# Chunk stage of a hybrid decoder step: decays spread over the partitions by transfers from DRAM, and the mask moved from the exponent to the scores

### What is the reference?

```python
def chunked_scan(q, k, v, log_a, s0):
    ...
    cum = jnp.cumsum(split(log_a.astype(jnp.float32)), axis=2)
    seg = cum[:, :, :, None] - cum[:, :, None, :]
    decay = jnp.exp(jnp.where(causal, seg, -jnp.inf))
    scores = jnp.einsum('bzign,bzjgn->bzijg', q, k)
    y_intra = jnp.einsum('bzijgr,bzjgrp->bzigrp', scores[..., None] * decay, v)
    to_end = jnp.exp(cum[:, :, -1:] - cum)
    chunk_states = jnp.einsum('bzjgn,bzjgrp->bzgrnp', k, v * to_end[..., None])
    chunk_decay = jnp.exp(cum[:, :, -1])
    ...
    y_inter = jnp.einsum('bzign,bzgrnp->bzigrp', q, s_in) * jnp.exp(cum)[..., None]
```

### What does the change do?

The cumulated decays are written to DRAM once a layer, all four kinds of rows beside them. Per chunk, SyncE's queue reads a group's four rows back into all 128 partitions (`cum_bc`, in free space of `hT`), and GpSimd's queue reads the 16 heads' rows (`crow`) instead of copying them. `decays` is gone from PE. ScalarE forms `dec` as exp(-relu(tok - cum)): the ramp keeps the exponent from being positive, and `keep` (1 where the mask is 0, else 0) on the scores replaces the mask. The rest is the same values in another order. VectorE multiplies the scores by `keep` where ScalarE copied them. Matmuls for the new states are moved ahead of `outputs(2)`.

```diff
...
         C = sb("C", [128, NCST])
-        mask = ctx.enter_context(nc.sbuf_tensor("mask", [128, 2, 128], mybir.dt.bfloat16))
+        keep = sb("keep", [128, 128])
         col = sb("col", [128, NCOL])
...
         chunk_out = hT_flat[:, 6 * T:6 * T + KT * 128]
+        cum_bc = hT_flat[:, 0:4 * 4 * CH].rearrange("p (q r j) -> p q r j", q=4, r=4)
+        row_vals = [nc.dram_tensor(f"row_vals{l}", (H_SSD, 4, SEQ), F32, kind="Internal").ap() for l in range(DEPTH)]
+        cum_vals = [nc.dram_tensor(f"cum_vals{l}", (NCH, H_SSD, CH), F32, kind="Internal").ap() for l in range(DEPTH)]
+        cum_rows = [v.rearrange("c (q r) j -> (c q) (r j)", r=4) for v in cum_vals]
         sample_in = [chunk_in[0], AR[:, 40 * T + KT * 128:40 * T + 2 * KT * 128]]
...
                         load_unit(G_IN + g, s)
+                    if g == 0:
+                        sp.wait_ge(cum_out, 16 * (l + 1))
+                        for c in range(NCH):
+                            for q in range(4):
+                                if c > 0:
+                                    sp.wait_ge(ck_dec, 4 * (l * NCH + c - 1) + q + 1)
+                                    sp.wait_ge(ck_ec, 4 * (l * NCH + c - 1) + q + 1)
+                                sp.dma_start(cum_bc[:, q, :, :].rearrange("p r j -> p (r j)"),
+                                             cum_rows[l][4 * c + q:4 * c + q + 1, :].to_broadcast([128, 4 * CH])).then_inc(ld_cum[q], 16)
                 with sp.Fori(1, 4) as g:
...
+                pool.dma_start(row_vals[l], rows_kept[0:H_SSD, :, 0:SEQ]).then_inc(rows_out, 16)
+                pool.dma_start(cum_vals[l].rearrange("c h j -> h c j"), rows_kept[0:H_SSD, R_CUM, 0:SEQ].rearrange("p (c j) -> p c j", j=CH)).then_inc(cum_out, 16)
                 for n in range(RING):
...
                 pool.wait_ge(ck_0, l + 1)
+                pool.wait_ge(rows_out, 16 * (l + 1))
                 apart(pool)
...
                 for c in range(NCH):
-                    pool.wait_ge(ck_seg, 4 * (l * NCH + c) + 1)
-                    rows = hT[0:H_SSD, 0:4, 0:SEQ].rearrange("p i (c j) -> p i c j", j=CH)
-                    pool.tensor_copy(crow[0:H_SSD, :, :], rows[:, :, c, :]).then_inc(ck_r, 1)
+                    if c > 0:
+                        pool.wait_ge(ck_t, l * NCH + c)
+                    pool.dma_start(crow[0:H_SSD, :, :], row_vals[l][:, :, c * CH:(c + 1) * CH]).then_inc(ck_r, 16)
                     for i in range(TURN_SAMPLE + max(2 * c - 1, 0), TURN_SAMPLE + 2 * c + 1):
...
                     pe.wait_ge(ck_x, 2 * it + 2)
-                    pe.wait_ge(ck_r, it + 1)
+                    pe.wait_ge(ck_r, 16 * it + 16)
                     pe.wait_ge(ck_ye, 2 * it + 1)
...
                     for i in range(3):
-                        last = pe.transpose(PS[:, 7, i * H_SSD:(i + 1) * H_SSD], crow[0:H_SSD, R_NCUM + i, :], C[0:H_SSD, K_ID:K_ID + H_SSD])
+                        last = pe.transpose(PS[:, 7, i * H_SSD:(i + 1) * H_SSD], crow[0:H_SSD, (R_CUM, R_DT, R_TE)[i], :], C[0:H_SSD, K_ID:K_ID + H_SSD])
                     last.then_inc(ck_t, 1)
...
-                    def decays(q):
...
-                        if q == 0:
-                            pe.wait_ge(ck_tok, 4 * it + 1)
-                            pe.wait_ge(ck_atok, 2 * it + 1)
-                        elif q == 1:
-                            pe.wait_ge(ck_mr, 2 * it + 1)
-                            pe.wait_ge(ck_tok, 4 * it + 4)
-                        else:
-                            pe.wait_ge(ck_exp, 20 * it + 5 * (q - 1))
-                        seg, cum = 7 - q % 2, 2 + q % 2
-                        mm(PS[:, seg, :], mask[:, 0, :], mask[:, 1:2, :].to_broadcast([128, 4, CH]),
-                           start=True, stop=False, skip_group_check=True)
-                        for r in range(4):
-                            h = 4 * q + r
-                            pick = C[0:H_SSD, K_ID + h:K_ID + h + 1].to_broadcast([H_SSD, CH])
-                            o = slice(r * CH, (r + 1) * CH)
-                            mm(PS[:, seg, o], pick, crow[0:H_SSD, 0, :], start=False, stop=(r == 3), skip_group_check=True)
-                            last = mm(PS[:, cum, o], pick, crow[0:H_SSD, 0, :], start=True, stop=True)
-                        last.then_inc(ck_seg, 1)
...
-                    decays(0)
-                    decays(1)
                     pe.wait_ge(ck_atok, 2 * it + 2)
...
                     outputs(0)
-                    decays(2)
                     outputs(1)
-                    decays(3)
-                    outputs(2)
                     pe.wait_ge(ck_sc, it + 1)
                     mm(PS[:, 5, :], btok[:, 0, :], vend[:, 0:8, :], start=True, stop=True)
+                    pe.wait_ge(ck_atok, 2 * it + 1)
+                    mm(PS[:, 2, :], btok[:, 1, :], vend[:, 8:16, :], start=True, stop=True)
+                    outputs(2)
                     outputs(3)
-                    pe.wait_ge(ck_exp, 20 * it + 20)
-                    mm(PS[:, 2, :], btok[:, 1, :], vend[:, 8:16, :], start=True, stop=True)
+                    pe.wait_ge(ck_tok, 4 * it + 4)
                     for h in range(H_RET):
...
                     A(xc[:, 12:24, :], Pc[:, KV:KV + 12, c, :], ACT.Copy).then_inc(ck_x, 1)
...
+                    def from_start(q):
+                        act.wait_ge(ld_cum[q], 16 * it + 16)
+                        A(ec[:, q % 2, :, :].rearrange("p a b -> p (a b)"), cum_bc[:, q, :, :].rearrange("p a b -> p (a b)"), ACT.Exp).then_inc(ck_ec, 1)
...
+                    def between(q):
+                        for r in range(4):
+                            h = 4 * q + r
+                            own.mark(A(dec[:, q % 2, r, :], cum_bc[:, q, r, :], ACT.Relu, scale=-1.0, bias=tok[:, 0, h:h + 1]))
+                        own.settle()
+                        A(dec[:, q % 2, :, :], dec[:, q % 2, :, :], ACT.Exp, scale=-1.0).then_inc(ck_dec, 1)
...
+                    own.restart()
+                    act.wait_ge(ck_0, l + 1)
+                    apart(act)
+                    from_start(0)
                     act.wait_ge(ck_t, it + 1)
...
                     A(vtok.rearrange("p a b -> p (a b)"), PS[:, 4, :], ACT.Copy).then_inc(ck_atok, 1)
-                    act.wait_ge(ck_s, it + 1)
-                    act.wait_ge(ck_m, 12 * it + 1)
-                    A(sc.rearrange("p a b -> p (a b)"), PS[:, 5, 0:2 * CH], ACT.Copy).then_inc(ck_sc, 1)
+                    from_start(1)
                     act.wait_ge(ck_tok, 4 * it + 1)
                     for q in range(4):
-                        act.wait_ge(ck_seg, 4 * it + q + 1 + 1)
                         if q >= 2:
...
                             act.wait_ge(ck_m, 12 * it + 3 * (q - 1) + 1)
-                        for r in range(4):
...
-                            h = 4 * q + r
-                            A(dec[:, q % 2, r, :], PS[:, 7 - q % 2, r * CH:(r + 1) * CH], ACT.Exp, bias=tok[:, 0, h:h + 1]).then_inc(ck_exp, 1)
-                        A(ec[:, q % 2, :, :].rearrange("p a b -> p (a b)"), PS[:, 2 + q % 2, :], ACT.Exp).then_inc(ck_exp, 1)
+                            from_start(q)
+                        between(q)
                     act.wait_ge(ck_y, 4 * it + 4)
...
             own.then(dve.tensor_reduce(ramp[:, 0:1], AR[:, 0:128], AX.X, ALU.add))
-            dve.tensor_copy(mask[:, 0, :], ident)
-            dve.tensor_copy(mask[:, 1, :], C[:, K_MASK:K_MASK + CH])
+            ts(keep[:, :], C[:, K_MASK:K_MASK + CH], 0.0, None, ALU.is_ge)
             for l in range(DEPTH):
...
                 dve.wait_ge(pj, tile0 + 1 + NT)
-                own.then(dve.tensor_copy(hT[0:H_SSD, 0:4, 0:SEQ], rows_kept[0:H_SSD, :, 0:SEQ]))
                 for b in range(RING):
...
                        ALU.mult).then_inc(ck_mr, 1)
+                    tt(sc, PS[:, 5, 0:2 * CH].rearrange("p (g j) -> p g j", j=CH), keep[:, :].unsqueeze(1).to_broadcast([128, 2, CH]), ALU.mult).then_inc(ck_sc, 1)
                     dve.wait_ge(ck_sc, it + 1)
...
                             turn_one(TURN_SAMPLE + 2 * c + q // 2, chunk_in, chunk_out)
-                        dve.wait_ge(ck_exp, 20 * it + 5 * q + 5)
+                        dve.wait_ge(ck_ec, 4 * it + q + 1)
                         dve.tensor_copy(cd[:, 4 * q:4 * q + 4].unsqueeze(2), ec[:, q % 2, :, CH - 1:CH]).then_inc(ck_m, 1)
                         dve.wait_ge(ck_m, 12 * it + 3 * q + 1 + 1)
+                        dve.wait_ge(ck_dec, 4 * it + q + 1)
                         tt(dec[:, q % 2, :, :], dec[:, q % 2, :, :], sc[:, g:g + 1, :].to_broadcast([128, 4, CH]), ALU.mult).then_inc(ck_m, 1)
...
```

More of the change, by code:

```diff
@@ L298, in decoder_step @@
         dt_q, dt_e, dt_r = sem("dt_q"), sem("dt_e"), sem("dt_r")
-        ck_0 = sem("ck_0")
+        ck_0, rows_out = sem("ck_0"), sem("rows_out")
         ck_x, ck_r = sem("ck_x"), sem("ck_r")
@@ L302, in decoder_step @@
         ck_s, ck_sc, ck_mr = sem("ck_s"), sem("ck_sc"), sem("ck_mr")
```

(5 more changed lines are left out.)

### What did one profiled run look like?

How to read it: one execution, slowest core, us unless ns; L and a number is a source line. 1 busy time by engine, 2 the same in 40 slices (tenths; PEclk the granted TensorE clock), 3 DMA queues, 4 the chain that set the end, 5 groups by cost and what they waited for, 6 DMA issues and landing times. The chain is left out here.

```text
span 4385.2 us, 47443 instructions
## 1 busy us (share of the span) xinstructions
PE 4052.1 (92%) x17030; PEld 3035.9 (69%) x17030; DVE 2883.7 (66%) x5990; ACT 648.7 (15%) x1103; POOL 1678.6 (38%) x1926
## 2 busy tenths in 40 slices
PE   8999788999999997989899998799999999899897
PEld 6877677855556656777678777688555566487775
DVE  4742464399999973666557425644999999556665
ACT  1200430111113310000012014201111133100000
POOL 2421114423334444555434211243233344445652
PEclk9988889999999999999999878999999999999998
DMA  6964229968888997999779532499788899979994
GB/s 251 346 219 136 77 82 319 339 247 308 307 302 313 373 398 275 345 332 344 262 254 346 182 125 62 136 321 315 267 309 298 291 347 372 393 278 341 334 348 180
DMA packets 399148, 1213.75 MB, mean 277 GB/s; under 512 B 43024, under 2 KB 125040, under 8 KB 398320
## 3 DMA queue, kind: packets, MB, share of 16 engines
q0 software_dynamic: 202880, 689.81, 44.4%
q1 hardware_dynamic: 142128, 474.39, 29.8%
q10 hardware_dynamic: 53952, 47.19, 3.2%
HBM read 974.27 MB, written 236.97 MB: 276 GB/s over the span
## 5 line engine op out<-in xcount | busy, mean ns | idle before, releaser
L866 PE MATMUL PS<-hT,AR 128*128 128x392 f32 x4096 | 1374.5, 496 | 12.2 <-ACT AR L1106 8.1
L866 PEld LDWEIGHTS PS<-hT,AR 128*128 128x128 f32 x4096 | 778.5, 192 | 570.1 <-issue 17.2
L909 PE MATMUL PS<-AR 128*128 128x264 f32 x4096 | 943.5, 392 | 109.4 <-DVE xT L1579 73.0
L909 PEld LDWEIGHTS PS<-AR 128*128 128x128 f32 x4096 | 784.0, 193 | 268.7 <-DVE xT L1579 97.1
L644 PE MATMUL PS<-hT,ring 128*128 128x260 f32 x3840 | 899.3, 399 | 14.9 <-DVE hT L1173 10.2
L644 PEld LDWEIGHTS PS<-hT,ring 128*128 128x128 f32 x3840 | 763.0, 199 | 143.9 <-issue 11.8
L1196 DVE STREAM_TRANSPOSE AR<-AR 128x1024 f32<-128x1024 f32 x240 | 293.6, 1237 | 468.4 <-DMA AR<-u_tab 319.6
L564 POOL DMA_INDIRECT AR<-v_tab,AR x312 | 351.1, 1125 | 645.2 <-DVE AR L1541 552.7
L1579 DVE TENSOR_TENSOR xT<-xT,PS 128x264 f32<-128x264 f32 x512 | 202.9, 425 | 357.8 <-PE PS L909 357.8
L1541 DVE SCALAR_TENSOR_TENSOR AR<-AR 128x1024 f32<-128x1024 f32 x308 | 395.1, 1283 | 20.0 <-DMA AR<-v_tab,AR 2.8
L564 POOL DMA_INDIRECT ring<-v_tab,AR x200 | 228.4, 1142 | 439.1 <-DVE AR L1541 412.9
(11 more groups left out here) (268 smaller groups left out, 3590.2 us busy)
## 6 DMA issues: line engine op xcount, KB each, us to landing
AR<-u_tab SPq DMA_DIRECT2D x64, 2048.0 KB, 12.9
AR<-v_tab SPq DMA_DIRECT2D x64, 2048.0 KB, 13.0
AR<-u_tab POOLq DMA_DIRECT2D x248, 512.0 KB, 6.4
u_rows<-AR POOLq DMA_DIRECT2D x448, 256.0 KB, 6.2
ring<-w SPq DMA_DIRECT2D x152, 512.0 KB, 6.3
hidden<-AR SPq DMA_DIRECT2D x64, 784.0 KB, 15.1
gates<-AR ACTq DMA_DIRECT2D x12, 2816.0 KB, 33.8
AR<-gates SPq DMA_DIRECT2D x64, 528.0 KB, 13.6
```

Source lines behind the costliest of these rows:

```text
L866: last = mm(PS[:, i % 4, 0:SIDE], U[j % 2][:, e, k, :], hT[:, k, T - SIDE:T], start=(k == 0), stop=(k == KT - 1))
L909: last = mm(PS[:, d % 4, 0:DENSE], V[b][:, e, d * 128:(d + 1) * 128], W[b][:, e, :], start=(e == 0), stop=(e == TG - 1))
```

### How long did it take before?

| | before |
|---|---|
| median of three runs | 4379.08 us |
| the profiled execution, span | 4385.2 us |
| PE busy | 4052.1 us (92%) |
| VectorE busy | 2883.7 us (66%) |
| ScalarE busy | 648.7 us (15%) |
| PE busy, 500 to 600 us (chunks of the first layer) | 84.32 us, granted clock 0.88 |
| VectorE, ScalarE busy in the same 100 us | 56.60, 49.62 us |

### What did the forecast say?

The prediction took the chunk stage to be bound by hand-offs, with ScalarE's exponents waiting for PE's decays matmuls. From 4379 us it took 29 for eight chunks and added 7 for two stage starts: 4357 us, range 4340 to 4380.

### Faster or slower?

About level: a run takes 0.45% less time than it did.

| | before | after |
|---|---|---|
| median | 4378.05 us (10 runs) | 4360.22 us (10 runs, 4347.65 to 4375.25) |
| the profiled execution, span | 4385.2 us | 4365.6 us |
| PE busy | 4052.1 us | 3971.1 us |
| ScalarE busy | 648.7 us | 667.1 us |
| last projection's eviction to first transpose, two layers | 11.9 us | 23.7 us |

The ratio of the times is 0.9955, 95% interval 0.9941 to 0.9969: 17.8 us faster by the medians, a gain of under 0.5%. The last two lines of the table are read from the two traces: 29.4 us are won in the chunks and 11.9 us are lost ahead of them. The balance is 17.5 us, close to the difference of the medians. The rest of the span is 4126.1 us before and 4124.0 us after (the span less the two lines).

The account below looks back on a forecast made before the run.

Parts of the forecast that it names:

- A chunk: 3.7 us less: Chunk stage: without the decays' matmuls on PE, the last exponent ends at 18.9 us instead of 22.6; 29 us over eight chunks.
- The 8.8 us: End of each chunk: time from its last exponent's end to the next chunk's start, read before the change and kept.
- four Relu: ScalarE, per group of four heads: priced as the four Exp, 1.14 us, within 2.6 us a group instead of 1.75.
- wait for a buffer: ScalarE in a chunk: groups 2 and 3 wait until PE has used the buffers of groups 0 and 1.
- a longer ScalarE: Chunk stage: ScalarE needs 2.6 us a group instead of 1.75, but can start 5 us into the chunk.
- The start of a stage: Start of each layer's stage: rows' transfer stands behind two 512 KB loads, about 3.5 us later, 7 us for two layers.
- needed later: Start of each layer's stage: the broadcasts queue behind four weight tiles, but are needed later than the rows.
- The way to a slower time: Every chunk: rows' transfer or broadcasts sit behind table loads and stores, 6 us more in each of eight, 4400 us; slower 0.11.

### Why was the prediction right in its outcome, and which term was off?

**The result.** The time was predicted at 4357 us, in a range of 4340 to 4380 us; it was 4360.22 us. The direction and the cause held. The gain was under 0.5% (ratio 0.9955 by the runs, 0.4% by the medians), which the forecast had given 0.41, a little less than the 0.48 for more than that. One term was too small, and the largest one fits in its sum better than in its parts.

**The main cause.** The kernel is 17.8 us faster because the matmuls that spread the decays left the tensor engine's chain in the chunk stage, and ScalarE no longer waits for them: the eight chunks took 247.3 us before and 217.8 us after, and the start of the two stages took 11.9 us more. With the matmuls put back, read by nobody and waited for by nobody, the chunks took 234.7 us, so the tensor engine's own time for them is worth 16.8 us. With the old hand-offs put back as well (ScalarE's exponents behind the matmuls, the matmuls behind the exponents before the last, and the old order of the two exponents) they took 253.4 us: another 18.8 us. That is 6.2 us above the kernel before, the price of the rest of the change. The sizes hold for this order of putting things back, and the 18.8 us can hold some of the price of ScalarE's added work, which is waited for in full only with the old hand-offs.

**A chunk: 3.7 us less.** Foretold as 29 us over eight chunks, measured 29.4. That the sum fits this well is partly luck. The forecast reckoned every chunk alike, 27.7 us with the last exponent 18.9 us into it and 8.8 us from there to the next chunk. The last exponent came where it was expected: 17.0 to 19.9 us into the six chunks that are followed by another, 18.8 in the mean. The 8.8 us had been exact in the kernel before, but they did not hold in the changed one: 8.8 to 12.0 us, 9.8 in the mean. So these chunks took 28.6 us and saved 2.9 us each. The last chunk of each layer made up for it and saved 6.0 us, since its last exponent came 6.3 us earlier in the first layer and 5.0 us in the second. Part of the longer end is the tensor engine's clock: in four of the six chunks its last matmuls for the outputs ran at a granted clock of 0.50 to 0.60 and took 1.9 to 2.1 us, against 1.2 and 1.3 us at 1.00 in the other two. In one of the four, a wait of VectorE came on top (below).

Two details: four Relu had been priced at the 1.14 us of four Exp and took 1.26 us; four Exp on the same rows in SBUF took 1.26 us too, in the kernel without the ramp. And ScalarE was to wait for a buffer ahead of the third and of the fourth group. It waited ahead of the third only; the fourth follows at ScalarE's own pace, 2.4 us a group where 2.6 had been reckoned. No table was loaded for Relu: a chunk that is followed by another has one table load of 1.28 us, before and after. This agrees with the Trainium skill, "ScalarE: Activation LUTs", section "Table sets: the hidden batching unit", by which Relu is in every set.

**Where ScalarE stands.** The forecast reckoned a longer ScalarE, but one that VectorE and the tensor engine partly hide. Without the ramp and its second pass ScalarE had 19.9 us less work in the two stages, and the chunks were only 7.3 us shorter (210.6 us). This held.

**The start of a stage: mis-sized.** This is the term of the sum that was off. The rows' transfer was put 3.5 us a layer later than the old copy, 7 us in all, for standing behind two table loads of 512 KB, priced at their 4.5 us each. It was 5.9 us a layer, 11.9 us in all. The forecast set the broadcasts aside with "needed later": it asked when they are needed, not what they hold up. They were at least half of it. With the rows' transfer ahead of the loads, two layers won 5.4 us and the 32 KB still took 6.5 us to land; with the first broadcasts held back until the rows had landed as well, they landed in 2.0 us, two layers won another 6.7 us, and the start was as short as before (11.7 against 11.9 us). The loads beside them, 7.0 and 8.1 us in the changed kernel, were back at 4.0 and 4.8. So, in this order, the queue accounts for some 5 us and the traffic of the other queue for some 7; the broadcasts held back without the move were not run. The Trainium skill, "DMA: Bandwidth & Descriptors", section "Issuing engines are not separate DMA queues", says that transfers started by the scalar, the sync or the gpsimd engine run on the same DMA engines and interleave. The trace agrees: 32 KB from GpSimd's queue took 2.0 us without SyncE's broadcasts in flight and 6.5 us with them.

**The way to a slower time.** It was that the rows' transfer is late in every chunk. It was late in the first chunk of each layer only; in the others the tensor engine waited for ScalarE's copy of the inputs. A smaller loss inside the chunks came from stores: once, in the third chunk of the first layer, VectorE waited 2.3 us to turn a tile until the last one was stored, as the two tiles now follow more closely. The next chunk began 12.0 us after the last exponent there.

**The moved state matmuls.** Two matmuls for the new states had also been moved ahead, and the forecast gave that no worth. With them back in their old place the two starts and the eight chunks together were 2.2 us longer, and the ratio to the kernel before was 0.9964 (0.9953 to 0.9975) against 0.9955 (0.9941 to 0.9969): no difference that can be told apart.

### What carries over to other kernels?

Where no engine is full, price a change by the hand-offs as well as by the busy time. Here about half of what left the chain was the matmuls' own time (16.8 us), and the other half (18.8 us) came with the hand-offs: a second engine no longer waited for them. To tell the two apart, the matmuls were put back first with nobody waiting for them and then with the waits.

A small transfer that the next stage waits for goes first in its queue, and the bulk transfers of the other queues go behind its landing, when they are not needed yet. Here one wait and one moved line took 12.0 us off the two starts (23.7 to 11.7 us). The ratio to the kernel before fell from 0.9955 (0.9941 to 0.9969) to 0.9929 (0.9912 to 0.9946), some 11 us.

Where the rest of a long kernel wavers by more than the effect, read the stage's own length from the traces and use the total as a cross-check. And compare a forecast with the trace part by part: here a sum of eight equal chunks came out right to 0.4 us, while six of them had gained 0.8 us less than reckoned and two 2.3 us more.

### What did the runs show of the hardware that was not expected?

At the start of the first layer's stage the landing time of the same transfer of 32 KB spread from 2.0 to 7.7 us with what else was in flight: 2.0 us with two loads of 512 KB issued behind it in its queue and no broadcasts, 6.5 us when four broadcasts of 256 KB on the other queue were in flight as well, 7.7 us beside them and behind the two loads.

The tensor engine's granted clock in the chunk stage, a mean over stretches at its two levels, fell from 0.86 and 0.85 to 0.80 and 0.75 when its work there went from 212 to 144 us, and was 0.84 and 0.87 with the matmuls back. In the first three chunks of a layer, the last group of output matmuls ran at 1.00 in all six chunks of the kernel before, and at 0.50 to 0.60 in four of the six of the changed one. There it took 1.9 to 2.1 us instead of 1.2 to 1.3. So in these four places the lower clock cost some 0.6 to 1 us each; what it cost in the rest of the chunks was not measured.
